# Expert blocks taken in turns from both halves of the sorted list, with weight rows left out where the buffer holds them

## The chip, the core and the metric

The kernel runs on one core of one Trainium2 chip. The metric is the device time of one execution in microseconds. Three runs of the kernel before gave a median of 6921.16 us (6917.35 to 6927.32).

## The reference, cut to what matters

One step of a decoder layer with 4096 prompt tokens and 8 x 4 sample tokens of width 1024: a combined projection, sparse attention beside a recurrent branch, an output projection, and then the mixture of experts that this change is about. Each token goes to its top 2 of 8 experts in the best of 4 groups, so there are 32 experts and 8256 pairs of token and expert:

```python
order = jnp.argsort(flat_e)
padded = (counts + MOE_BLOCK - 1) // MOE_BLOCK * MOE_BLOCK     # MOE_BLOCK = 128
dest = pad_start[e_sorted] + jnp.arange(m) - start[e_sorted]
def expert_block(args):
    xb, e = args                                               # 128 rows of one expert
    return (jax.nn.silu(xb @ exp_w_gate[e]) * (xb @ exp_w_up[e])) @ exp_w_down[e]
out = jax.ops.segment_sum(yb, slot_tok, num_segments=n_tok + 1)[:n_tok]
```

The pairs are sorted by expert and each expert's list is padded to a multiple of 128. The order in which the blocks are worked off doesn't change what is computed. All data are float32.

## The kernel before, in words

The kernel is a chain of phases: setup, `phase_ada`, `phase_project`, `phase_attend`, `phase_sample`, `phase_mix`, and then the three that the change touches or feeds, `phase_dispatch`, `phase_experts` and `phase_combine`. Each phase ends with a barrier of all engines. There is no planner: every engine has a program of its own, written by hand, and semaphores tie them together.

`phase_dispatch` works out where every pair goes. VectorE runs one chain (`Chain.link`: every instruction waits for the one before). From the counts `BASE` it finds the end of each expert's padded list (`end`), from that the slot of each pair (`DEST`, [128, 2, 33] int32). A slot is split into its lane (lowest 7 bits) and its block (`at_[:, 1, :]`), and 66 rounds of three one-hot instructions (`row`, `col`) with one matmul each turn this around into `TOK`, for each of the NB = 96 blocks the token of each lane. At last `be`, the expert of each block times 128, is found by comparing the 96 block starts with the 32 ends, and `WIDX` = `be` + partition number is, for each block, the row of the weights that each partition is to hold.

`phase_experts` runs the 96 blocks. The weights of an expert are 3 x 1 MB: 128 rows of 8 KB each in `ex_wg` (gate), `ex_wu` (up) and `ex_wd` (down); each has two buffers, and block b uses buffer b mod 2. The first six steps and the last ones are written out, and those between are a loop over pairs of steps. In step st:

- GpSimd (POOL) issues the indirect gathers in this order: `x` of block st+2 (lines 2149 to 2154); gate and up of block st+1, once TensorE's `gu` of block st-1 is done (line 2166); and down of block st+1, once `down` of block st-1 is done (line 2170). Before each of the first two it copies a column of `TOK` or `WIDX` into a small index tile (`ti`, `wi`).
- TensorE transposes `x` of block st+1 (`ex_pT`, line 2199), then runs the gate and up projections of block st (`ex_pg`, `ex_pu`, line 2208), which wait for the `x` transposed and for both gathers of `w`; then the down projection of block st-1 (`ex_pY`, line 2218) and the transposes of `g` of block st (`ex_pH`, line 2226).
- ScalarE copies `xT`, takes the sigmoid and evacuates `y`; VectorE forms gate times up and copies `hT`; SyncE stores the 512 KB of `y` to `ys` at the rows of the block (line 2182).

`phase_combine` gathers for every token its two rows of `ys` by `DEST`, and adds, scales and normalises them.

In the trace `ex_x`, `ex_wg` and so on are the tiles; `DMA_INDIRECT` on POOL is the issue of a gather.

Of the kernel before, what the change touches and what calls it, by code (L numbers as in the profile page):

```python
# [10 lines left out]
I32 = mybir.dt.int32  # L11
U32 = mybir.dt.uint32
ALU = mybir.AluOpType
# [4 lines left out]
P = 128  # L18
# [22 lines left out]
NE, EG, NG = 32, 8, 4  # L41
FE = 256
NB = (2 * (SEQ + SR) + NE * (P - 1)) // P
BISECT = 30


def wait(e, sem, v):

    if not (isinstance(v, int) and v <= 0):
        e.wait_ge(sem, v)  # L50
# [1975 lines left out]
def phase_dispatch(nc, A, S):  # L2026

    with ExitStack() as ctx:
        stage = ctx.enter_context(phase_end(nc))
        sb = lambda n, s, d=F32: ctx.enter_context(nc.sbuf_tensor(n, s, d))  # L2030
# [4 lines left out]
        J = 2 * T  # L2035
        io = sb("dp_io", [P, P], I32); lane = sb("dp_lane", [P, P], BF16); digit = sb("dp_digit", [P, 2, J], I32); at_ = sb("dp_at", [P, 2, J])
        row = sb("dp_row", [P, J, P], BF16); col = sb("dp_col", [P, J, 2, NB], BF16); pK = pb("dp_pK", [P, 2, NB])
        cmp_ = sb("dp_cmp", [P, NB, NE]); be = sb("dp_be", [P, NB]); part = sb("dp_part", [P, 1]); pi = sb("dp_pi", [P, 1], I32)
        names = "setup counters hot found own".split()
        s = {n: stage.semaphore("dp_" + n) for n in names}  # L2040
        DEST, TOK, WIDX = S["DEST"], S["TOK"], S["WIDX"]
        with nc.Block() as block:
# [18 lines left out]
            def _(e):  # L2061
                ch = Chain(e, s["own"])
# [15 lines left out]
                flat = DEST[:, :, :].rearrange("p k t -> p (k t)")  # L2078
                ch.link(e.tensor_scalar(digit[:, 0, :], flat, 127, None, ALU.bitwise_and))
                ch.link(e.tensor_scalar(digit[:, 1, :], flat, 7, None, ALU.arith_shift_right))  # L2080
                ch.link(e.tensor_copy(at_[:, :, :], digit[:, :, :]))
                ch.link(e.tensor_copy(lane[:, :], io[:, :]))
                ch.link(e.tensor_copy(part[:, :], pi[:, :]))
                for j in range(J):
# [6 lines left out]
                ch.link(e.tensor_tensor(cmp_[:, :, :], slots[:, :].unsqueeze(2).to_broadcast([P, NB, NE]), end[:, :].unsqueeze(1).to_broadcast([P, NB, NE]), ALU.is_ge))  # L2091
                ch.link(e.tensor_reduce(be[:, :], cmp_[:, :, :], AX.X, ALU.add))
                ch.link(e.tensor_scalar(be[:, :], be[:, :], float(NE - 1), float(P), ALU.min, ALU.mult))
                ch.link(e.tensor_scalar(WIDX[:, :], be[:, :], part[:, :], None, ALU.add))
                e.wait_ge(s["found"], 1)
                ch.link(e.tensor_copy(slots[:, :], pK[:, 1, :]))
                ch.link(e.scalar_tensor_tensor(TOK[:, :], pK[:, 0, :], float(P), slots[:, :], ALU.mult, ALU.add))
# [2 lines left out]
def phase_experts(nc, A, S):  # L2100

    with ExitStack() as ctx:
        stage = ctx.enter_context(phase_end(nc))
        sb = lambda n, s, d=F32: ctx.enter_context(nc.sbuf_tensor(n, s, d))
# [8 lines left out]
        TOK, WIDX = S["TOK"], S["WIDX"]  # L2113
        wgv = A["exp_w_gate"].rearrange("o e (p c) f -> (o e p) (c f)", c=DC)
        wuv = A["exp_w_up"].rearrange("o e (p c) f -> (o e p) (c f)", c=DC)
        wdv = A["exp_w_down"].rearrange("o e (p c) n -> (o e p) (c n)", c=FC)
# [16 lines left out]
        def pair(e, name, b, q, n):  # L2133

            if isinstance(b, int):
                wait(e, s[f"{name}{q}"], 16 * n * (b // 2 + 1) if b >= 0 else 0)
            else:
                e.wait_ge(s[f"{name}{q}"], b * (8 * n) + (16 * n - 8 * n * q))

        with nc.Block() as block:  # L2140
            @block.gpsimd
            def _(e):
                def body(st, par):
                    column = lambda ap, b: ap[:, b:b + 1] if isinstance(b, int) else ap[:, ds(b, 1)]
                    b = st + 2
                    if valid(b):
                        if not isinstance(b, int) or b >= 2:
                            pair(e, "x", b - 2, par, 1)
                        e.tensor_copy(ti[:, par:par + 1], column(TOK, b)).then_inc(s["ix0"], 1)
                        e.wait_ge(s["ix0"], b + 1)  # L2150
                        wait(e, s["T"], b - 1)
                        e.sem_inc(s["tick"], 1)
                        e.indirect_dma_start(out=x[:, par, :], out_offset=None, in_=S["h2"],
                                             in_offset=bass.IndirectOffsetOnAxis(ap=ti[:, par:par + 1], axis=0)).then_inc(s[f"x{par}"], 16)
                    b = st + 1
                    if valid(b):
                        q = 1 - par
                        if not isinstance(b, int) or b >= 2:
                            pair(e, "w", b - 2, q, 2)
                            pair(e, "d", b - 2, q, 1)  # L2160
                        e.tensor_copy(wi[:, q:q + 1], column(WIDX, b)).then_inc(s["ix1"], 1)
                        e.wait_ge(s["ix1"], b + 1)
                        wait(e, s["gu"], b - 1)
                        for dst, src in ((wg, wgv), (wu, wuv)):
                            e.sem_inc(s["tick"], 1)
                            e.indirect_dma_start(out=dst[:, q, :], out_offset=None, in_=src,
                                                 in_offset=bass.IndirectOffsetOnAxis(ap=wi[:, q:q + 1], axis=0)).then_inc(s[f"w{q}"], 16)
                        wait(e, s["down"], 2 * (b - 1))
                        e.sem_inc(s["tick"], 1)
                        e.indirect_dma_start(out=wd[:, q, :], out_offset=None, in_=wdv,  # L2170
                                             in_offset=bass.IndirectOffsetOnAxis(ap=wi[:, q:q + 1], axis=0)).then_inc(s[f"d{q}"], 16)
                steps(e, body)

            @block.sync
# [261 lines left out]
```

## Time and profile before

| | |
|---|---|
| median of 3 runs | 6921.16 us |
| profiled execution, its own time | 6920.14 us |
| its span | 6918.0 us |
| TensorE busy in the span | 6101.4 us (88%) |
| granted TensorE clock, mean | 0.952 |
| moved over HBM | read 552.07 MB, written 137.73 MB |
| experts' stage in the span | from about 5440 to 6700 us |

Busy times come from one profiled execution. Times in the trace are counted from the span's start. The granted clock is given in parts of full speed: 1.00 is 2.4 GHz and 0.50 is 1.2 GHz, and a value between them is the mean of a stretch that has both. "Idle before, <- releaser" says how long an engine had waited ahead of an instruction and which event ended that wait.

### The profile page before, as it was taken

Reading aid. Unit: us, or ns where it says so; the run is one execution under the profiler, and the core shown is the slowest. Engines: PE = TensorE matmul, PEld = TensorE weight load, DVE = VectorE, ACT = ScalarE, POOL = GpSimd, SP = SyncE. Lnnn points to the kernel's source line nnn. Section 1 sums busy time; section 2 is a strip of 40 time slices with the busy share of each in tenths; the row PEclk is TensorE's granted clock in tenths of the full one; section 3 lists DMA queues with packets and bytes.
Section 4 is the critical chain, followed back from the end, with each engine's and each line's share of the span. In section 5 each row is a group of like instructions: output and inputs, shape, how many; then the busy total and the mean of one; then the engine's idle time right before and its main releaser. Section 6 shows DMA issues by size and latency. Waiting matters only on the chain. (4 is left out here: it accounts for less than half of the span.)

```text
span 6918.0 us, 109075 instructions
## 1 busy us (share of the span) xinstructions
PE 6101.4 (88%) x36730; PEld 3804.3 (55%) x36730; DVE 4264.9 (62%) x9678; ACT 4095.4 (59%) x6372; POOL 1766.8 (26%) x4391
## 2 busy tenths in 40 slices
PE   7999997899999999999999999788998699999960
PEld 4888885334444444444444555374555466777640
DVE  2555554898988888899998986544666401011027
ACT  2555554898999998999999987222333112222125
POOL 0111110442311223333333322101111133333235
PEclk9999999999999999999999999879999799999985
DMA  3121111000000000000000000543332488888888
GB/s 136 46 46 48 45 39 31 8 8 8 4 6 7 6 6 6 7 7 9 9 9 8 8 9 9 190 165 105 103 104 94 167 330 316 333 338 336 304 303 311
DMA packets 282653, 695.52 MB, mean 101 GB/s; under 512 B 105733, under 2 KB 151813, under 8 KB 242228
## 3 DMA queue, kind: packets, MB, share of 16 engines
q0 software_dynamic: 68256, 424.70, 16.6%
q1 hardware_dynamic: 210770, 252.20, 11.1%
q10 hardware_dynamic: 3172, 12.86, 0.5%
q8 instruction: 247, 4.05, 0.2%
q14 instruction: 208, 1.70, 0.1%
HBM read 552.07 MB, written 137.73 MB: 100 GB/s over the span
## 5 line engine op out<-in xcount | busy, mean ns | idle before, releaser
L1110 DVE TENSOR_SCALAR_CACHE_REDUCE at_junk<-at_key,at_thr 128x1376 int8<-128x1376 f32 (+50 forms) x990 | 1483.7, 1507 | 56.1 <-POOL at_thr L872 30.0
L906 ACT ACTIVATE at_junk<-at_key,at_thr 128x1056 int8<-128x1056 f32 (+48 forms) x990 | 1106.9, 1121 | 74.6 <-POOL at_thr L872 54.2
L1169 DVE CUSTOM_DVE_ANT_0 at_sm<-at_pS,at_drop 128x512 f32<-128x512 f32 (+3 forms) x1136 | 715.0, 646 | 117.3 <-PE at_pS L996 115.5
L996 PE MATMUL at_pS<-keep_KT,at_q 64*128 64x512 f32 (+3 forms) x2304 | 613.5, 609 | 90.3 <-DVE at_mx L1169 86.9
L1027 PEld LDWEIGHTS at_pT<-keep_ident,at_sm 128*128 128x128 f32 x4224 | 459.7, 142 | 394.8 <-issue 359.7
L955 ACT ACTIVATE at_pt_sb<-at_pT 128x1024 f32<-128x1024 f32 (+2 forms) x576 | 547.7, 951 | 156.0 <-PE at_pT L1027 153.5
L1027 PE MATMUL at_pT<-keep_ident,at_sm 128*128 128x128 f32 x4224 | 588.1, 281 | 6.7 <-ACT at_sm L948 3.6
L2261 DVE TENSOR_TENSOR ex_gu<-ex_pg,ex_sg 128x256 f32<-128x256 f32 x96 | 40.8, 425 | 893.4 <-ACT ex_sg L2243 893.4
L1038 PE MATMUL at_pO<-at_pt_sb,keep_V 128*64 128x128 f32 x8448 | 590.8, 280 | 0.7 <-DVE at_oT L1182 0.7
L862 POOL TENSOR_SCALAR at_kk<-at_cnt_act 128x1 f32<-128x1 f32 x960 | 234.8, 245 | 1391.2 <-ACT at_junk L906 1282.3
L1007 PE MATMUL at_pD<-keep_IKT,at_iq 32*128 32x512 f32 (+3 forms) x2060 | 553.1, 613 | 9.4 <-ACT at_relu L930 8.6
L930 ACT ACTIVATE at_relu<-at_pD 128x1024 f32<-128x1024 f32 (+3 forms) x515 | 491.1, 954 | 68.7 <-PE at_pD L1007 64.2
L1038 PEld LDWEIGHTS at_pO<-at_pt_sb,keep_V 128*64 128x64 f32 x8448 | 451.4, 137 | 104.8 <-issue 104.8
L604 PE MATMUL pj_ptm<-keep_w_in,pj_hT 128*128 128x355 f32 (+1 forms) x1584 | 478.4, 462 | 0.0
L628 PE MATMUL pj_pcm<-pj_hT,keep_w_in 128*128 128x128 f32 x4224 | 477.1, 275 | 0.0
L628 PEld LDWEIGHTS pj_pcm<-pj_hT,keep_w_in 128*128 128x128 f32 x4224 | 474.4, 192 | 0.2
L2208 PE MATMUL ex_pg<-ex_wg,ex_xT 128*128 128x256 f32 x1536 | 383.7, 407 | 95.3 <-DMA ex_wu<-in_exp_w_up,ex_wi 87.6
L871 POOL TENSOR_SCALAR at_delta<-at_cnt_dve,at_kk 128x1 f32<-128x1 f32 x960 | 310.3, 323 | 587.3 <-DVE at_junk L1110 547.3
L2243 ACT ACTIVATE ex_sg<-ex_pg 128x256 f32<-128x256 f32 x96 | 36.8, 383 | 707.3 <-PE ex_pu L2208 707.3
L945 ACT ACTIVATE at_sm<-at_sm,at_negm 128x512 f32<-128x512 f32 (+22 forms) x256 | 427.3, 1670 | 0.7 <-DVE at_negm L1176 0.6
L872 POOL TENSOR_SCALAR at_thr<-at_delta,at_thr 128x1 f32<-128x1 f32 x960 | 375.7, 391 | 90.1
L604 PEld LDWEIGHTS pj_ptm<-keep_w_in,pj_hT 128*128 128x128 f32 x1584 | 297.8, 190 | 165.6 <-issue 0.5
(449 smaller groups left out, 10381.3 us busy)
## 6 DMA issues: line engine op xcount, KB each, us to landing
scratch_ys<-ex_y SPq DMA_DIRECT2D x96, 512.0 KB, 2.6
scratch_x<-mx_x SPq DMA_DIRECT2D x33, 512.0 KB, 6.4
scratch_h<-mx_h SPq DMA_DIRECT2D x33, 512.0 KB, 2.6
cb_x<-scratch_x SPq DMA_DIRECT2D x33, 512.0 KB, 5.5
pj_x<-in_x_prompt SPq DMA_DIRECT2D x32, 512.0 KB, 3.4
sa_V<-in_ada_w SPq DMA_DIRECT2D x8, 2048.0 KB, 11.5
mx_x<-in_x_prompt SPq DMA_DIRECT2D x32, 512.0 KB, 5.5
out_y_prompt<-cb_out SPq DMA_DIRECT2D x32, 512.0 KB, 4.6
```

The source lines that it names most:

```text
L604: last = e.matmul(ptm[:, n, 0:hi - lo], hT[:, t % 2, k, :], w[:, k, lo:hi], start=k == 0, stop=k == DC - 1)
L628: last = e.matmul(pcm[:, c // RC, c % RC, :], w[:, k, C_XR + c * P:C_XR + (c + 1) * P], hT[:, t % 2, k, :], start=k == 0, stop=k == DC - 1)
L906: e.activation(junk[:, used(t, at.start, at.stop)], src[:, at], ACT.Sign, bias=bias, scale=-1.0, accum_out=cA[:, x:x + 1]).then_inc(sem("c ...
L930: e.activation(r[:, n % 3, :, 0:w], (pS if bank(n) else pD)[:, :, 0:w], ACT.Relu).then_inc(s["relu"], 1)
L945: last = e.activation(row, row, ACT.Exp, bias=negm[:, n % 2, kv:kv + 1], scale=-1.0, accum_out=den[:, n % 8, kv, 0:1])
L955: e.activation(PTs[:, m % 2, :, 0:w], pT[:, :, 0:w], ACT.Copy).then_inc(s["evac"], 1)
L996: last = e.matmul(pS[:, kv, 0:w], Q[rows, t % 4, p, :], KT[rows, c * CUT:c * CUT + w], start=True, stop=True)
L1007: last = e.matmul((pS if bank(n) else pD)[:, k, 0:w], IQ[rows, t % 4, hh, :, :].rearrange("p g n -> p (g n)"), IKT[rows, c * CUT:c * CUT + ...
L1027: last = e.transpose(pT[:, kv, j:j + P], sm[:, kv, at + j:at + j + P], ident)
L1038: last = e.matmul(pO[HD * kv:HD * kv + HD, 0:P], V[:, k, HD * kv:HD * kv + HD], PTs[:, m % 2, kv, j:j + P], start=k == 0, stop=k == TILE[t])
L1110: e.tensor_scalar(junk[:, used(t, 0, N)], src[:, 0:N], value, None, ALU.is_ge, ALU.add, accum_out=cD[:, x:x + 1]).then_inc(sem("found", t), 1)
L1169: e.tensor_tensor_reduce(sm[:, kv, at:at + w], pS[:, kv, 0:w], gone, -HD ** -0.5, -NEG, ALU.add, ALU.min, mx[:, pair(t, p) % 2, kv, c:c + ...
```

## The change

The blocks keep their contents, but they are numbered in another order. The sorted list of 96 blocks is cut into halves; block b of the first half becomes block 2b, block 48 + b of the second half becomes 2b + 1. Since block number mod 2 picks the buffer, each buffer gets the blocks of one half in sorted order. `at_[:, 1, :]` and with it `TOK` and `DEST` are renumbered, and `WIDX` is written in the new order.

In `WIDX` the entry is raised by `BEYOND` = 2^20 where the block's expert is the one of the block before it in the same half, except on the 16 partitions p for which p & 7 equals p >> 4 (0, 8, 17, 25, 34, 42 and so on). The three weight gathers get `bounds_check=NE * P - 1, oob_is_err=False`: a row number above 4095 is skipped, and the row of the buffer stays as it is. The 16 rows are loaded every time, with the values that the buffer already holds.

```diff
+BEYOND = 1 << 20
@@ phase_dispatch
+        lane8 = sb("dp_lane8", [P, 2], I32); skip = sb("dp_skip", [P, 1]); late = sb("dp_late", [P, J]); again = sb("dp_again", [P, NB])
@@
                 ch.link(e.tensor_copy(at_[:, :, :], digit[:, :, :]))
+                ch.link(e.tensor_scalar(late[:, :], at_[:, 1, :], float(NB // 2), 1.0 - NB, ALU.is_ge, ALU.mult))
+                ch.link(e.scalar_tensor_tensor(at_[:, 1, :], at_[:, 1, :], 2.0, late[:, :], ALU.mult, ALU.add))
+                ch.link(e.scalar_tensor_tensor(flat, at_[:, 1, :], float(P), at_[:, 0, :], ALU.mult, ALU.add))
+                ch.link(e.tensor_scalar(lane8[:, 0:1], pi[:, :], 7, None, ALU.bitwise_and))
+                ch.link(e.tensor_scalar(lane8[:, 1:2], pi[:, :], 4, None, ALU.arith_shift_right))
+                ch.link(e.tensor_tensor(skip[:, :], lane8[:, 0:1], lane8[:, 1:2], ALU.not_equal))
+                ch.link(e.tensor_scalar(skip[:, :], skip[:, :], float(BEYOND), None, ALU.mult))
@@
-                ch.link(e.tensor_scalar(WIDX[:, :], be[:, :], part[:, :], None, ALU.add))
+                ch.link(e.memset(again[:, :], 0.0))
+                for h in range(2):
+                    at = slice(h * NB // 2 + 1, (h + 1) * NB // 2)
+                    ch.link(e.tensor_tensor(again[:, at], be[:, at], be[:, at.start - 1:at.stop - 1], ALU.is_equal))
+                ch.link(e.tensor_scalar(again[:, :], again[:, :], skip[:, :], part[:, :], ALU.mult, ALU.add))
+                turns = lambda b: b.rearrange("p (h j) -> p h j", h=2)
+                ch.link(e.tensor_tensor(WIDX[:, :].rearrange("p (j h) -> p h j", h=2), turns(be[:, :]), turns(again[:, :]), ALU.add))
@@ phase_experts, GpSimd
-                            e.indirect_dma_start(out=dst[:, q, :], out_offset=None, in_=src,
+                            e.indirect_dma_start(out=dst[:, q, :], out_offset=None, in_=src, bounds_check=NE * P - 1, oob_is_err=False,
@@
-                        e.indirect_dma_start(out=wd[:, q, :], out_offset=None, in_=wdv,
+                        e.indirect_dma_start(out=wd[:, q, :], out_offset=None, in_=wdv, bounds_check=NE * P - 1, oob_is_err=False,
```

## Rows read from the trace of the kernel before

**Rows 1.** The page: span in 40 slices, queues, two DMA issues.
```profile
PE   7999997899999999999999999788998699999960
PEclk9999999999999999999999999879999799999985
DMA  3121111000000000000000000543332488888888
...
q0 software_dynamic: 68256, 424.70, 16.6%
...
scratch_ys<-ex_y SPq DMA_DIRECT2D x96, 512.0 KB, 2.6
```

**Rows 2.** Windows: projection, dispatch, experts and two stretches of it, combine.
```profile
core 0: us, PE busy (x) PEld busy (x) DVE busy (x) ACT busy (x) POOL busy (x), PEclk, DMA share, GB/s
150.00:250.00 100.00, 100.00 (x638) 82.88 (x637) 57.61 (x163) 56.88 (x129) 15.48 (x23) 1.00 0.16 44
5385.00:5440.00 55.00, 22.49 (x66) 6.82 (x66) 53.16 (x224) 0.00 (x0) 0.32 (x2) 0.50 0.01 1
5455.00:6700.00 1245.00, 1146.86 (x4784) 862.16 (x4784) 122.30 (x288) 247.63 (x382) 392.70 (x564) 0.97 0.86 321
5955.00:6055.00 100.00, 94.56 (x404) 70.83 (x404) 11.04 (x26) 20.81 (x32) 33.45 (x48) 1.00 0.90 337
6455.00:6555.00 100.00, 88.62 (x349) 66.45 (x348) 8.92 (x21) 18.21 (x28) 29.28 (x42) 0.91 0.84 306
6700.00:6918.00 218.00, 0.00 (x0) 0.00 (x0) 160.81 (x132) 110.19 (x132) 119.17 (x166) 0.50 0.89 321
```

**Rows 3.** Timeline of TensorE: start us, us, instruction, [idle before <- releaser].
```profile
6033.77 3.72 PE L2208 MATMUL ex_pg<-ex_wg,ex_xT 128*128 128x256 f32 x16 [0.31 <-DMA ex_wu<-in_exp_w_up,ex_wi]
...
6451.76 3.62 PE L2208 MATMUL ex_pu<-ex_wu,ex_xT 128*128 128x256 f32 x16
...
6461.85 5.41 PE L2208 MATMUL ex_pg<-ex_wg,ex_xT 128*128 128x256 f32 x16 [1.92 <-DMA ex_wu<-in_exp_w_up,ex_wi]
6467.09 3.62 PE L2208 MATMUL ex_pu<-ex_wu,ex_xT 128*128 128x256 f32 x16
6475.10 3.62 PE L2208 MATMUL ex_pg<-ex_wg,ex_xT 128*128 128x256 f32 x16
6478.56 3.62 PE L2208 MATMUL ex_pu<-ex_wu,ex_xT 128*128 128x256 f32 x16
6491.47 6.53 PE L2208 MATMUL ex_pg<-ex_wg,ex_xT 128*128 128x256 f32 x16 [4.74 <-DMA ex_wu<-in_exp_w_up,ex_wi]
```

**Rows 4.** Tiles ex_wu, then ex_ti (the x gathers): who waited, landing.
```profile
  PE ex_pg L2208: 87.6, 59
...
DMA to landing us min/median/max: 6.2/8.4/10.2
...
DMA to landing us min/median/max: 4.4/6.5/11.9
```

**Rows 5.** Timeline of TensorE: first up matmuls of block 1 and of block 95.
```profile
5470.66 0.59 PE L2208 MATMUL ex_pu<-ex_wu,ex_xT 128*128 128x256 f32 x2
...
6683.60 0.60 PE L2208 MATMUL ex_pu<-ex_wu,ex_xT 128*128 128x256 f32 x2
```

**Rows 6.** Timeline of POOL, one undisturbed step.
```profile
6459.62 0.93 POOL L2170 DMA_INDIRECT ex_wd<-in_exp_w_down,ex_wi  x1 [5.22 <-PE ex_pY L2218]
6461.58 0.96 POOL L2153 DMA_INDIRECT ex_x<-scratch_h,ex_ti  x1 [0.83 <-POOL ex_ti L2149]
6463.58 0.96 POOL L2166 DMA_INDIRECT ex_wg<-in_exp_w_gate,ex_wi  x1 [0.83 <-POOL ex_wi L2161]
6464.84 0.94 POOL L2166 DMA_INDIRECT ex_wu<-in_exp_w_up,ex_wi  x1 [0.30 <-issue]
6474.95 0.94 POOL L2170 DMA_INDIRECT ex_wd<-in_exp_w_down,ex_wi  x1 [9.17 <-PE ex_pY L2218]
```

**Rows 7.** Tile cb_ya: the dearest gathers on POOL (ns min/median/max).
```profile
L2319 POOL DMA_INDIRECT cb_ya<-scratch_ys,keep_DEST x33: 933/1827/1897, 6700.5 to 6887.5; - x33
```

**Rows 8.** Timeline of dispatch: the chain on VectorE, its end, and POOL's start.
```profile
5395.11 0.20 DVE L2079 TENSOR_SCALAR dp_digit<-keep_DEST 128x66 int32<-128x66 int32 x1
5395.34 0.20 DVE L2080 TENSOR_SCALAR dp_digit<-keep_DEST 128x66 int32<-128x66 int32 x1
5395.57 0.23 DVE L2081 CAST dp_at<-dp_digit 128x132 f32<-128x132 int32 x1
...
5438.99 0.26 DVE L2097 SCALAR_TENSOR_TENSOR keep_TOK<-dp_pK,dp_slots 128x96 int32<-128x96 f32 x1
5440.20 0.19 POOL L2149 COPY ex_ti<-keep_TOK 128x1 int32<-128x1 int32 x1 [54.69 <-POOLq L78]
```

## The prediction

> **What bounds the kernel now.** I read the page first [rows 1]: TensorE is busy for 88% of the span, but its row of the slices stays at nines only until the last quarter; there the DMA row, near zero for the middle of the kernel, rises to eights. The change touches three stages of that quarter, so the windows come next [rows 2]. Dispatch (5385 to 5440) is VectorE alone: 53.2 of 55 us busy. The experts' stage (5455 to 6700) has TensorE busy for 1146.9 of 1245 us and the DMA engines at 0.86 of their time, 321 GB/s, so both are near their limit and the page cannot say which waits for which. The combine (6700 to 6918) has no TensorE work, DMA at 0.89.
>
> The timeline of TensorE tells the two apart [rows 3]. A block that waits for nothing goes through gate, up, down, the transposes of g and of the next x with no gap, and its up projection starts 11.47 us after the one before (6467.09 to 6478.56). A block that waits does so in one place, ahead of its first gate matmul, and for one thing, the gather of `ex_wu`: 1.92 us at 6461.85, 4.74 at 6491.47. The waits sum to 87.6 us in 59 places [rows 4]; the one of 4.38 us before the first block is start-up and stays. Where the wait is short the sixteen gate matmuls then take 3.72 us (waits of 0.31 to 0.98); after 1.92 they take 5.41 and after 4.74 they take 6.53, against 3.62 without a wait. The granted clock agrees: 1.00 (2.4 GHz) in a stretch where waits are short, 0.91, so partly the lower level of 1.2 GHz, in the stretch with the long ones [rows 2]. A wait over about 2 us therefore costs some 1.7 us more than itself. Of the 95 starts 22 lie within 0.01 us of 11.46, and 15 lie 15.3 or more apart, as 6451.76 and 6467.09 [rows 3] (first and last block in [rows 5]).
>
> So this stage is TensorE's, plus the late weights. From the up projection of block 1 at 5470.66 to that of block 95 at 6683.60 [rows 5] are 1212.9 us for 94 steps, 12.90 each. At 11.46 they would be 1077.2. **135.7 us** is all that faster weights can give back.
>
> **Why the weights are late.** The POOL timeline [rows 6] shows the order: down gather of block b (it waits for TensorE's down projection of block b-2), x gather, then gate and up gathers of block b+1. From the down gather to the up gather are 5.2 us (6459.62 to 6464.84). The next down gather is the one at 6474.95, and the gate matmuls that need the up rows start at 6475.10 [rows 3, 6], 0.15 us behind it. In a step of 11.46 the up gather has 11.46 - 5.2 + 0.15 = 6.4 us to land. It lands in 6.2 to 10.2 us, median 8.4 [rows 4]: on average 2 us late from an undisturbed cadence; the following block then has those 2 us more and is on time. This is the alternation of long and short steps.
>
> **The change, part by part.** *The skipped rows.* The blocks are sorted by expert. Taken in turns from both halves, each buffer sees only one half, in order, so a gather moves all 128 rows only where an expert begins: at most 32 + 1 times, whatever the routing. Routing the given inputs by the reference gives every expert at least one block (84 real ones, the 12 spare ones counted to the last expert) and a cut between two experts: 32 full loads, 64 with 16 rows of 128. In the new order 7 full loads follow directly on another full one (one is the pair 0 and 1 that fills the buffers), 24 follow on a light one. The other 16 rows are 128 KB instead of 1 MB; per block the mean falls from 4 MB to 1 + 3 x (32 + 64/8)/96 = 2.25 MB, and at 321 GB/s [rows 2] from some 13 us to 7.3, below 11.46.
>
> *A light block* (64): its up gather moves an eighth of a megabyte. No row shows such a gather. The nearest one is x, 0.5 MB, 4.4 us at least to land [rows 4], which is under 6.4; that is the upper bound, 2.6 us (the plain store of `ex_y`, [rows 1]) the lower one. With either no wait is left: cost 0.
>
> *A full block after a light one* (24): gate and up still move 2 MB, but the down gather ahead of them is light, 0.88 MB or 2.9 us of traffic less. The up gather then should land near the lower end of its 6.2 to 10.2 [rows 4]. Bounds for the wait are 0 (6.2 us) and 2.0 (8.4, nothing gained, with 1.7 on top where it crosses 2 us). I take 6.9, a wait of 0.5, because the best cases of the trace already had all of the traffic and still came in at 6.2: 24 x 0.5 = 12 us. Too short to lower the clock.
>
> *A full block after a full one* (6 besides the filling): as now. An average block pays 135.7 / 94 = 1.44 us, an isolated late one 15.3 - 11.46 = 3.9. I take 1.9: 11 us.
>
> The Trainium skill ("DMA: Bandwidth & Descriptors", Anatomy of one DMA) fits a gather with 2.0 us plus its bytes at 436 GB/s, so 4.4 us for 1 MB, and an up gather behind a gate gather issued 1.27 us earlier would land after 5.5 us; by this estimate the 24 waits would be 0 and the result 12 us lower. The trace does not agree: no 1 MB gather landed in under 6.2 us.
>
> *The check against the bound* on 288 gathers. A gather holds POOL for 0.96 or 0.94 us [rows 6]. POOL has time: in the undisturbed step it waits 5.2 us for TensorE. The trace has no checked gather. Lower bound 0; upper bound the dearest gather of the trace, the combine's, 1.83 us at the median against 0.93 [rows 7], so 0.9 more. The operands and the 128 row numbers stay the same, and the combine's dear ones run beside large VectorE work, which this stage lacks (VectorE 122 of 1245 us); I take 0, and keep the rest as a rival. If POOL's cover were gone, three dearer gathers would lie between the wait for `down` and the landing of the up rows.
>
> *Dispatch.* Seven small VectorE instructions are added ahead of the 66 one-hot rounds, five behind them in place of one, net 11. They lie in one chain on the engine that alone sets this stage, and experts start only behind it [rows 8]. Such links come 0.23 us apart (5395.11, 5395.34, 5395.57): 11 x 0.23 = **2.6 us** more, bounds 2.1 (0.19 each) and 3.3 (0.3).
>
> *The order of the blocks* moves rows of `ys` and the entries of `DEST`; the combine gathers by row in any case, with the same bytes. The x gathers, the stores and TensorE's work stay. TensorE at full load keeps its clock: granted 1.00 with TensorE busy for 100 of 100 us in the projection [rows 2]. Nothing else is late next: ScalarE and VectorE wait for TensorE in every step.
>
> **The sum.** -135.7 + 12 + 11 + 2.6 = -110 us. The profiled execution took 6920.1 (span 6918.0), 1.0 under the median of 6921.2, so the forecast is 6920.1 - 110.1 = 6810, or **6811** beside the median.
>
> **Rivals.** *A: what is still loaded is still late.* If full loads after light ones keep their latency, because it is that of two back-to-back gathers and not of the traffic ahead, each of the 30 meets an undisturbed cadence and pays up to 3.9 us: 117 us, result 6921.2 - 135.7 + 117 + 2.6 = 6905; at 2.0 each it is 60 us and 6848. For it: steps that wait less than the landing's median suggests are those after a late one. Against: DMA share of 0.86 with all 4 MB, so traffic counts. *B: slower.* The check makes the gathers dearer on POOL by d each, and 3d lie between `down` and the up rows. Full blocks then wait 0.5 + 3d, 1.7 more once over 2; light ones 3d - 2.0 if they land in 4.4 us. From d = 0.7 this eats the gain (30 x 4.3 + 64 x 0.1 = 135 us); at d = 0.9 it is 30 x 4.9 + 64 x 0.7 = 192 us and the result 6921.2 - 135.7 + 192 + 2.6 = 6980. For it: a gather twice as dear exists [rows 7]. Against: POOL's 5.2 us of waiting, and an operation that compares 128 numbers. *C: it doesn't do what it says.* Skipped rows keep their place in the transfer (moved elsewhere or emitted empty at full cost): 6921.2 + 2.6 = 6924.
>
> **How the numbers follow.** Forecast 0.72, its own range 6785 (no wait left but start-up: -135.7 + 2.1, rounded) to 6838 (the 24 waits at 1.5). A 0.14, spread from 6838 to 6905; B 0.09; C 0.05. The range 6784 to 6872 takes in the forecast and some 0.09 of A. A measurement of this kernel tells 0.2%, 14 us, from no change: faster 0.72 + 0.13 = 0.85, same 0.01 + 0.05 = 0.06, slower 0.09.
>
> **What would show it.** In the profile of the changed kernel: up projections 11.46 us apart in some 60 of 95 steps; waits of TensorE for `ex_wu` down from 87.6 to some 25 us, in about 30 places; the granted clock of the stage 0.99 or 1.00; the software queue's bytes down by 64 x 3 x 0.92 = 176 MB of 425 [rows 1]; the stage some 113 us shorter, dispatch 2.6 longer, the combine the same. Rival A shows as 30 waits of 2 us or more; B as gathers over 1.5 us on POOL; C as an unchanged DMA share. The prediction fails if the light gather lands later than 6.4 us, or if something of the step other than the weights is late at 11.46.

## The result

The changed kernel took 6871.57 us (median of 4 runs, 6865.29 to 6878.94) beside 6922.65 for the kernel before: a ratio of 0.9933, 95% interval 0.9915 to 0.995. It is faster by some 51 us, less than half of the 110 that were forecast; the time lies at the upper end of the range, 0.4 us inside it, and is that of rival A. Run once more, beside e9, e10 and e4 again, it took 6881.03 against 6917.31 (0.9943, 0.9926 to 0.9959), 36 us less. What was expected of that run:

> The changed kernel as it stands, run beside the next three on one chip, since stages ahead of the experts differ by up to 20 us between executions. 6872 (6862 to 6882); its experts' stage again 84 us over the floor between the up projections of blocks 1 and 95.

### The profile after

From the page of the changed kernel: the slices, the software queue and the line of all DMA packets. They answer [rows 1].

```profile
PE   6999998899999999999999989798999699999960
...
PEclk9999998999999999999999999889999799999985
DMA  3121111000000000000000000452333255557558
...
DMA packets 282654, 519.45 MB, mean 76 GB/s; under 512 B 127237, under 2 KB 173317, under 8 KB 263732
...
q0 software_dynamic: 68256, 248.63, 10.7%
```

The software queue moved 424.70 MB and moves 248.63 now, 176 less, as worked out. In the experts' stage the DMA row falls from eights to fives and a seven (its last eight is the combine). The number of packets in the queue is the same 68256 as before. The bytes here are those of the packets: the page's line of HBM traffic does not follow the skipped rows, it reads 552.07 MB in both kernels and in e6.

The windows of the changed kernel: dispatch, experts' stage, a stretch of it with long waits, combine. They answer [rows 2].

```profile
core 0: us, PE busy (x) PEld busy (x) DVE busy (x) ACT busy (x) POOL busy (x), PEclk, DMA share, GB/s
5391.00:5449.00 58.00, 22.51 (x66) 6.88 (x66) 55.31 (x235) 0.00 (x0) 0.32 (x2) 0.50 0.01 1
5455.00:6656.00 1201.00, 1132.04 (x4800) 856.32 (x4798) 122.25 (x288) 250.98 (x385) 415.50 (x572) 0.98 0.55 188
...
6440.00:6540.00 100.00, 91.99 (x378) 68.92 (x377) 10.19 (x24) 20.52 (x32) 31.70 (x45) 0.95 0.54 188
6656.00:6874.00 218.00, 0.00 (x0) 0.00 (x0) 160.82 (x132) 110.19 (x132) 119.35 (x166) 0.50 0.88 321
```

The DMA engines are busy for 0.55 of the stage instead of 0.86. The combine takes 218 us as before. Yet the granted clock of the stage is 0.98 and not 1.00, and TensorE still waits. This is who waited for the tile `ex_wu`, and how long its gathers took to land, in the changed kernel; it answers [rows 4]:

```profile
  PE ex_pg L2223: 55.7, 27
...
DMA to landing us min/median/max: 3.4/4.2/9.9
```

The waits fell from 87.6 us in 59 places to 55.7 in 27, start-up among them, not to 25. Most of the waits are gone and those that are left are long. Here is one of them, ahead of block 19, a full block behind a light one, on the timeline of TensorE in the changed kernel (columns as in [rows 3]):

```profile
5691.78 1.06 PE L2214 MATMUL ex_pT<-keep_ident,ex_x 128*128 128x128 f32 x8
5695.59 5.40 PE L2223 MATMUL ex_pg<-ex_wg,ex_xT 128*128 128x256 f32 x16 [2.75 <-DMA ex_wu<-in_exp_w_up,ex_wi]
5700.82 3.62 PE L2223 MATMUL ex_pu<-ex_wu,ex_xT 128*128 128x256 f32 x16
```

The same step on the timeline of POOL, which answers [rows 6]:

```profile
5681.13 0.98 POOL L2185 DMA_INDIRECT ex_wd<-in_exp_w_down,ex_wi  x1 [5.05 <-PE ex_pY L2233]
5683.22 0.98 POOL L2168 DMA_INDIRECT ex_x<-scratch_h,ex_ti  x1 [0.90 <-POOL ex_ti L2164]
...
5685.29 1.02 POOL L2181 DMA_INDIRECT ex_wg<-in_exp_w_gate,ex_wi  x1 [0.90 <-POOL ex_wi L2176]
5686.61 0.99 POOL L2181 DMA_INDIRECT ex_wu<-in_exp_w_up,ex_wi  x1 [0.30 <-issue]
5692.59 0.98 POOL L2185 DMA_INDIRECT ex_wd<-in_exp_w_down,ex_wi  x1 [4.99 <-PE ex_pY L2233]
```

The up gather goes out at 5686.61 and its rows are there 8.9 us later, at 5695.5. Undisturbed, the gate matmuls would follow the transposes at 5692.7: it had 6.1 us and needed 8.9, and the wait of 2.75 us then cost 5.40 - 3.62 = 1.8 us of slower matmuls as well.

Stages ahead of dispatch differ by up to 23 us from one execution to the next (dispatch begins between 5381 and 5404 in the profiles), so all experiments are compared in one measure as well: the time from the start of the up projection of block 1 to that of block 95, less 94 steps of 11.46 us (1077.2). I call it the excess. It is read from one profiled execution of each kernel; the two kernels that were profiled twice differ by 3.7 and 1.6 us between their profiles, so differences of a few us say nothing.

| kernel | timed, us | ratio to before (95%) | up projections of blocks 1 and 95 start at | excess, us |
|---|---|---|---|---|
| before | 6922.65 | | 5470.66, 6683.60 | 135.7 |
| the change | 6871.57 | 0.9933 (0.9915 to 0.995) | 5478.54, 6639.84 | 84.1 |
| the change again | 6881.03 | 0.9943 (0.9926 to 0.9959) | 5492.97, 6658.02 | 87.8 |
| e1 order and check, all rows | 6961.81 | 1.0072 (1.0053 to 1.0092) | 5469.95, 6704.61 | 157.4 |
| e7 check alone | 6945.42 | 1.0056 (1.0039 to 1.0073) | 5473.62, 6710.18 | 159.3 |
| e2 skip in sorted order | 6884.49 | 0.9956 (0.9944 to 0.9968) | 5492.39, 6670.60 | 101.0 |
| e6 all blocks light | 6791.48 | 0.9825 (0.9807 to 0.9842) | 5488.55, 6565.76 | 0.0 |
| e8 up gather of 16 rows | 6820.45 | 0.9869 (0.9846 to 0.9891) | 5480.97, 6588.45 | 30.2 |
| e9 numbers copied first | 6862.98 | 0.9918 (0.9889 to 0.9947) | 5483.46, 6629.28 | 68.6 |
| e3 x behind gate and up | 6849.71 | 0.9899 (0.9876 to 0.9922) | 5483.05, 6615.67 | 55.4 |
| e4 gate and up early | 6809.20 | 0.9848 (0.9825 to 0.9871) | 5487.02, 6576.16 | 11.9 |
| e4 again | 6799.88 | 0.9834 (0.9811 to 0.9856) | 5469.44, 6560.21 | 13.5 |
| e5 before, gate and up early | 6922.45 | 1.0012 (1.0 to 1.0024) | 5478.06, 6686.95 | 131.6 |
| e10 sorted skip, early | 6847.33 | 0.9903 (0.9876 to 0.993) | 5469.09, 6609.52 | 63.2 |

Read block by block from the starts of the up projections, the 84.1 us of the change are 79.8 in the 24 full blocks behind a light one (3.3 each, a mean wait of 2.24 us; in 12 of the 24 the gate matmuls ran over 4 us), 4.5 in the 6 full blocks behind a full one, and nothing (-0.3) in the 64 light ones. The routing was as worked out: the waits over 2 us stand at the 24 places alone.

### The profile page after: what moved, and what is told of

Its sections match the earlier page's. It is cut to its first block and busy times, and to the rows that moved or that the text cites. A ratio compares the mean times of both kernels' runs of the same rounds, so it can differ in the third digit from the quotient of the medians.

```text
span 6874.5 us, 109374 instructions
## 1 busy us (share of the span) xinstructions
PE 6092.7 (89%) x36730; PEld 3796.5 (55%) x36730; DVE 4267.3 (62%) x9689; ACT 4096.6 (60%) x6372; POOL 1783.2 (26%) x4391
## 2 busy tenths in 40 slices
DMA packets 282654, 519.45 MB, mean 76 GB/s; under 512 B 127237, under 2 KB 173317, under 8 KB 263732
## 3 DMA queue, kind: packets, MB, share of 16 engines
q0 software_dynamic: 68256, 248.63, 10.7%
q10 hardware_dynamic: 3172, 12.86, 0.5%
HBM read 552.07 MB, written 137.73 MB: 100 GB/s over the span
## 5 line engine op out<-in xcount | busy, mean ns | idle before, releaser
L2223 PE MATMUL ex_pg<-ex_wg,ex_xT 128*128 128x256 f32 x1536 | 371.8, 398 | 61.1 <-DMA ex_wu<-in_exp_w_up,ex_wi 55.7
```

## The experiments

After the result the theories were these. **Theory 1**: a full load is late by its own two megabytes and its place on POOL; what went ahead of it hardly matters. **Theory 2**: the traffic around it makes it late, so light neighbours make it cheap (the prediction's view). **Theory 3**: the check makes the gathers late.

### e6: is 11.46 us the floor?

```diff
-                ch.link(e.memset(again[:, :], 0.0))
+                ch.link(e.memset(again[:, :], 1.0))
                 for h in range(2):
-                    at = slice(h * NB // 2 + 1, (h + 1) * NB // 2)
-                    ch.link(e.tensor_tensor(again[:, at], be[:, at], be[:, at.start - 1:at.stop - 1], ALU.is_equal))
+                    ch.link(e.memset(again[:, h * NB // 2:h * NB // 2 + 1], 0.0))
```

> The changed kernel with its order of issue, but every block after the first of each half moves only its 16 rows (the others compute with the weights that lie in the buffer, so this is a leave-out of the weight traffic). It is the floor of the stage: all three theories of the full load say that no block waits, 11.46 in every step, the 84 us over the floor gone: 6787 (6780 to 6797). A stage longer than that would mean that the light loads or the check cost time by themselves.

6791.48 us, excess 0.0, 91 of 94 steps at 11.46 or 11.47. The floor of the forecast holds, with the longer dispatch, and light loads cost nothing. All that is missing sits in the full ones.

### e1 and e7: what the order and the check cost by themselves

e1 changes one number; e7 is the kernel before with the bound and nothing else.

```diff
-                ch.link(e.tensor_scalar(skip[:, :], skip[:, :], float(BEYOND), None, ALU.mult))
+                ch.link(e.tensor_scalar(skip[:, :], skip[:, :], 0.0, None, ALU.mult))
```

```diff
-                            e.indirect_dma_start(out=dst[:, q, :], out_offset=None, in_=src,
+                            e.indirect_dma_start(out=dst[:, q, :], out_offset=None, in_=src, bounds_check=NE * P - 1, oob_is_err=False,
...
-                        e.indirect_dma_start(out=wd[:, q, :], out_offset=None, in_=wdv,
+                        e.indirect_dma_start(out=wd[:, q, :], out_offset=None, in_=wdv, bounds_check=NE * P - 1, oob_is_err=False,
```

> The change with its order, its added instructions and its checked gathers, but with the raise set to 0, so that every gather moves all 128 rows. Theory 1 (a full load is late by its own two megabytes: the up gather lands 8.7 us after its issue, whatever went ahead of it, and has 6.4 us): this is the kernel before with the longer dispatch, all 96 blocks full, +2.7 us, 6925 (6918 to 6932); waits for ex_wu near 88 us; full up gathers land at a median of 8.4 to 8.7. Theory 3 (it is the check that makes the gathers late, 0.05 us each on POOL in the changed kernel and perhaps more up to the landing): slower than before by the waits that this adds, over 6935, with landings over 9. If the order of the blocks alone gave the gain, it would be near 6872.

> The kernel before with the bound check on its three weight gathers and nothing else; no row is ever out of bounds. It splits the 24 us by which the experts' stage and dispatch were longer in the run with the new order and the check but all rows moved. If the check is the cause: a gather holds POOL 0.05 us longer, so 0.15 to 0.2 us of the 6.4 us that the up gather has are gone, in a stage where nearly every second block waits: up to 94 x 0.2 = 19 us, 6940, the waits over 2 us more than 15. If the order of the blocks is the cause (other neighbours in HBM, other alternation): within 3 us of the kernel before.

e1: 6961.81 us, slower than before by 0.72%. e7: 6945.42, slower by 0.56%. e1 missed: theory 1 had put it at 6925, and it lies over the 6935 named for theory 3; e7 is a little over the 6940 expected if the check is the cause. Their excess is nearly the same, 157.4 and 159.3 us against 135.7, and the intervals of their ratios overlap, so the order of the blocks by itself shows neither gain nor cost; **the check costs 0.56% where every block is full**. Tiles `ex_wg` and `ex_wu` in e7, then who waited for `ex_wu` there (ns min/median/max for the gathers):

```profile
L2166 POOL DMA_INDIRECT ex_wg<-in_exp_w_gate,ex_wi x96: 1011/1016/1030, 5448.4 to 6693.5; - x96
...
L2166 POOL DMA_INDIRECT ex_wu<-in_exp_w_up,ex_wi x96: 987/991/1002, 5449.8 to 6694.8; - x96
...
  PE ex_pg L2208: 101.0, 61
```

Unchecked the two issues held POOL for 0.96 and 0.94 us [rows 6], checked for 1.02 and 0.99. From the down gather to the up gather are now 5.4 to 5.5 us (5681.13 to 5686.61 above) where they were 5.2, so every up gather has 0.2 to 0.3 us less. The waits grow from 87.6 to 101.0 us, and more of them cost clock: the gate matmuls ran over 4 us in 20 blocks instead of 15. Landings are at 8.7 us at the median, as in e1, against 8.4 before, and not over 9, so theory 3 as the main cause falls: the check is a small part, mostly by its time on POOL.

### e2: the skipped rows without the new order

```diff
-                ch.link(e.tensor_scalar(late[:, :], at_[:, 1, :], float(NB // 2), 1.0 - NB, ALU.is_ge, ALU.mult))
-                ch.link(e.scalar_tensor_tensor(at_[:, 1, :], at_[:, 1, :], 2.0, late[:, :], ALU.mult, ALU.add))
-                ch.link(e.scalar_tensor_tensor(flat, at_[:, 1, :], float(P), at_[:, 0, :], ALU.mult, ALU.add))
...
-                for h in range(2):
-                    at = slice(h * NB // 2 + 1, (h + 1) * NB // 2)
-                    ch.link(e.tensor_tensor(again[:, at], be[:, at], be[:, at.start - 1:at.stop - 1], ALU.is_equal))
+                ch.link(e.tensor_tensor(again[:, 2:NB], be[:, 2:NB], be[:, 0:NB - 2], ALU.is_equal))
...
-                turns = lambda b: b.rearrange("p (h j) -> p h j", h=2)
-                ch.link(e.tensor_tensor(WIDX[:, :].rearrange("p (j h) -> p h j", h=2), turns(be[:, :]), turns(again[:, :]), ALU.add))
+                ch.link(e.tensor_tensor(WIDX[:, :], be[:, :], again[:, :], ALU.add))
```

> The skipped rows without the new order: blocks in sorted order, a block's rows are skipped where the block two before it, the last one in its buffer, has the same expert. By the routing 50 of 96 blocks are then full, 12 of them after a light one and 37 after a full one. Theory 1: the 12 pay 3.3 us each as in the changed kernel, the 37 stand in unbroken runs and pay 1.4 on the average as in the kernel before: 40 + 52 = 92 us over the floor of 11.46 per step, 8 more than the changed kernel: 6880 (6868 to 6892). Theory 2 (the other traffic makes a full load late, so one with light neighbours would be cheap): 12 x 0.5 + 52 = 58, 26 less than the changed kernel: 6846.

6884.49 us, excess 101.0; expected by theory 1 were 6880 and 92. The 12 full blocks behind a light one hold 39.2 us of it, 3.3 each as in the change, so theory 2 falls here: light neighbours don't make a full load cheap. Their up gathers land after 8.3 us at the median, the 36 behind a full one after 8.9, so at most 0.6 us hang on the neighbour. These 36, all beyond block 1, hold 62.5 us, 1.7 each and not 1.4. In this issue order the turns are worth 13 to 17 us of excess.

### e8: half of the pair's bytes

```diff
+                            n = 16 if dst is wu and (not isinstance(b, int) or b >= 2) else P
-                            e.indirect_dma_start(out=dst[:, q, :], out_offset=None, in_=src, bounds_check=NE * P - 1, oob_is_err=False,
+                            e.indirect_dma_start(out=dst[0:n, q, :], out_offset=None, in_=src, bounds_check=NE * P - 1, oob_is_err=False,
-                                                 in_offset=bass.IndirectOffsetOnAxis(ap=wi[:, q:q + 1], axis=0)).then_inc(s[f"w{q}"], 16)
+                                                 in_offset=bass.IndirectOffsetOnAxis(ap=wi[0:n, q:q + 1], axis=0)).then_inc(s[f"w{q}"], 16)
```

> The changed kernel with the up gathers cut to 16 partitions from block 2 on (the up projection then uses rows that lie in the buffer; the up weights are left out). Gate and down gathers as in the change, the same 32 full blocks. Theory 1: a full load is late because the gate and up gathers together are 2 MB; with 1 MB the last row lands 3.1 us sooner (1.05 MB at 340 GB/s): full gate gathers land some 6.4 us after their issue with 7.7 to go, no waits, 6790 (6782 to 6800). If a full gather is late by something fixed in itself (its 128 descriptors, the check), the waits stay near 2 us in 24 places: 6860.

6820.45 us (two executions), excess 30.2, where 6790 and no waits were expected. The gate gather of a full block lands 6.4 us after its issue, as expected. But the up gather behind it, with 16 rows, still lands 6.8 us after its own (median of the 24; 8.7 in the change), 1.7 us after the gate's, and its wait falls from 2.24 to 0.75 us and not to nothing. Theory 1 holds in its direction; of the 3.1 us that the megabyte should have been worth only 1.9 came off. What holds a gather that follows a full one for the rest isn't settled.

### e9: a small dose of earlier issue

```diff
+                    b = st + 1
+                    if valid(b):
+                        q = 1 - par
+                        if not isinstance(b, int) or b >= 2:
+                            pair(e, "w", b - 2, q, 2)
+                            pair(e, "d", b - 2, q, 1)
+                        e.tensor_copy(wi[:, q:q + 1], column(WIDX, b)).then_inc(s["ix1"], 1)
                     b = st + 2
                     if valid(b):
                         if not isinstance(b, int) or b >= 2:
                             pair(e, "x", b - 2, par, 1)
...
                     b = st + 1
                     if valid(b):
                         q = 1 - par
-                        if not isinstance(b, int) or b >= 2:
-                            pair(e, "w", b - 2, q, 2)
-                            pair(e, "d", b - 2, q, 1)
-                        e.tensor_copy(wi[:, q:q + 1], column(WIDX, b)).then_inc(s["ix1"], 1)
                         e.wait_ge(s["ix1"], b + 1)
```

> The changed kernel with the copy of the weight rows' numbers moved ahead of the copy for x, so that the gate and up gathers no longer wait for it behind the x gather: they go out some 1.1 us earlier, nothing else moves and x stays ahead of them. A dose between none and the early issue. Theory 1 (landing fixed at 8.7 us, 6.1 us to go in the changed kernel, and a wait of over 2 us also halves the clock for a while): the mean wait of the 24 full blocks falls from 2.2 to 1.2 us and none is long enough for the clock: 24 x 1.25 + 5 = 35 us over the floor in place of 84: 6823 (6815 to 6835). If the wait cost only its own length, without the clock, it would be 84 - 24 x 1.1 = 58 and 6846.

This missed: 6862.98 us, 18 under the change run beside it where 49 were expected, and an excess of 68.6, not 35. Two things were wrong in the expectation. The pair went out 0.7 us earlier, not 1.1 (the up gather has 6.8 us until the next down gather, 5556.59 to 5563.35 on POOL, against 6.0 in the change). And the landing was not fixed: in the seven full blocks behind light ones where the record shows it, its median was 9.2 us; in the same seven it was 8.2 and 8.6 in the two profiles of the change. The x gather now stood 0.8 us closer ahead (1.3 us before the gate gather instead of 2.1). So the mean wait fell by 0.4 us, to 1.82. Theory 1 needs this correction, which e3 below bears out: half a megabyte of x directly ahead does push the pair back; a down gather that is over 5 us ahead does not, or hardly.

### e3: x behind the pair

The block of the x gather (`b = st + 2` down to its issue) moves from ahead of the pair to between up and down:

```diff
-                    b = st + 2
-                    if valid(b):
-                        if not isinstance(b, int) or b >= 2:
-                            pair(e, "x", b - 2, par, 1)
...
                                                 in_offset=bass.IndirectOffsetOnAxis(ap=wi[:, q:q + 1], axis=0)).then_inc(s[f"w{q}"], 16)
+                    b = st + 2
+                    if valid(b):
+                        if not isinstance(b, int) or b >= 2:
+                            pair(e, "x", b - 2, par, 1)
...
+                    b = st + 1
+                    if valid(b):
+                        q = 1 - par
                         wait(e, s["down"], 2 * (b - 1))
```

> The changed kernel with one move on POOL: the x gather is issued behind the gate and up gathers instead of ahead of them, so these go out 2.0 us earlier after the down gather. Nothing else differs. Theory 1: full up gathers still land 8.7 us after their issue, but now have 8.4 us: the 24 waits fall from 2.2 us to some 0.3 and no longer lower the clock, 84 us over the floor become 10 to 20: 6803 (6796 to 6815). Theory 2: the landing itself falls too, below 8, since the half megabyte of x no longer runs ahead of the pair. Theory 4 (the waits are at their place by chance of the step, and what else is late there comes up): 6860 or more.

6849.71 us, excess 55.4, where 6803 and 10 to 20 were expected. The waits of the stretch from block 2 on (waiting work, releaser: us in all, times, longest):

```profile
PE ex_pT L2217 <- DMA ex_x<-scratch_h,ex_ti: 42.6, 30, 2.2
```

The sign of theory 2 did appear: with x no longer ahead, the up gathers of the 24 landed after 7.6 us at the median (7.1 to 8.3) instead of 8.7. The traffic directly ahead of the pair is worth about 1 us; that of the down gather further ahead is not. The weights are no longer what is late. The x gather is: it stands behind two megabytes now, its rows are wanted 0.9 us sooner than the weights, and each full block behind a light one still costs 1.9 us. The wait has changed its place.

### e4: gate and up as early as their buffer is free

```diff
-                    b = st + 1
+                    b = st + 2
                     if valid(b):
-                        q = 1 - par
+                        q = par
                         if not isinstance(b, int) or b >= 2:
                             pair(e, "w", b - 2, q, 2)
...
+                    b = st + 1
+                    if valid(b):
+                        q = 1 - par
                         wait(e, s["down"], 2 * (b - 1))
```

> The changed kernel with the gate and up gathers of block b issued as soon as the gate and up projections of block b-2 are done, ahead of the down gather that waits for the down projection: some 6 us earlier than in the changed kernel. Theory 1: no full load is late any more, except in the run of five full blocks in a row (4 MB per 11.46 us are more than the 340 GB/s of the busiest stretches): the 84 us become 0 to 8: 6790 (6783 to 6800). If something else of the step is late at 11.46 us, it shows here as waits for other tiles and a time over 6810.

> The changed kernel with early issue once more, beside the changed kernel on the same chip: 6809 (6800 to 6818), 62 us under the change, its stage 12 us over the floor, nearly all of it in the five full blocks in a row.

6809.20 and, run again, 6799.88 us, where 6790 and then 6809 were expected: 0.9834 of the kernel before (0.9811 to 0.9856), and 81 us under the change on the same chip. The excess is 11.9 and 13.5, of which the full blocks behind a full one hold 10.5 and 10.7; the 24 behind a light one hold 0.5 and 0.6. The load of block 8, a full one behind a light one, in e4: its up gather on the timeline of POOL, and the down gather that follows it there:

```profile
5553.39 0.99 POOL L2181 DMA_INDIRECT ex_wu<-in_exp_w_up,ex_wi  x1 [0.30 <-PE ex_pY L2236]
5554.69 0.99 POOL L2188 DMA_INDIRECT ex_wd<-in_exp_w_down,ex_wi  x1 [0.30 <-issue]
```

and its gate matmuls on the timeline of TensorE:

```profile
5565.61 3.62 PE L2226 MATMUL ex_pg<-ex_wg,ex_xT 128*128 128x256 f32 x16
```

The waits of e4 from block 2 on (waiting work, releaser: us in all, times, longest):

```profile
PE ex_pT L2217 <- DMA ex_x<-scratch_h,ex_ti: 9.6, 8, 2.1
```

and the window of the same stretch (columns as in [rows 2]):

```profile
5490.00:6570.00 1080.00, 1070.29 (x4656) 813.52 (x4656) 118.73 (x280) 242.47 (x373) 403.31 (x556) 1.00 0.59 201
```

The up gather has 12.2 us (5553.39 to 5565.61) instead of 6.1. Full up gathers behind light ones still land 8.9 us after their issue (median of the 7 recorded; 9.1 for all 24 in the second run), so nothing became faster; there is only room for it. TensorE is busy for 1070.3 of 1080 us and the granted clock is 1.00. The cause of the missing 80 us is thereby shown: with the same bytes in the same blocks they are gone, so it was the time between issue and need of the lone full loads.

### e5 and e10: is it then the issue order alone?

e5 puts the same early issue on the kernel before, e10 on e2.

> The kernel before, with the early issue of the gate and up gathers alone: no new order, no check, no skipped rows, 4 MB per block. If the waits of the kernel before came only from the late issue, early issue alone gives all of them back: steps of 11.46, 6921 - 135 = 6786. Theory 1 says that both limits stand close together: with early issue the stage turns into one bound by traffic, 4.19 MB per block at the 340 GB/s of the busiest stretches, 12.3 us a step: 94 x 0.9 = 82 us over the floor in place of 136: 6868 (6855 to 6885).

> Skipped rows in sorted order (50 full blocks, 37 of them directly behind a full one) with the early issue of the gate and up gathers: what the new order is worth once no full load is late by its issue. Theory 1 with the traffic limit: full blocks in a row move 4 MB each, and the kernel before with early issue took 12.86 us a step there; 37 x 1.4 = 52 us over the floor, the 12 after a light one nothing: 1129 us from block 1 to 95 against 1089 in the new order with early issue; 6850 (6840 to 6862). If early issue alone settles it and the order is worth nothing, it is near 6809.

e5: 6922.45 us, 1.0012 (1.0 to 1.0024), excess 131.6. Early issue alone gives nothing at all, where I expected 54 us of it and 6868. Its window from block 2 on:

```profile
5490.00:6640.00 1150.00, 1051.64 (x4470) 790.17 (x4469) 113.23 (x267) 231.47 (x356) 372.50 (x537) 1.00 0.85 326
```

and two of its waits, from 5500 to 6640 us (columns as in e3), with one round on the timeline of POOL:

```profile
POOL ex_wi L2161 <- DMA ex_wd<-in_exp_w_down,ex_wi: 555.3, 88, 7.8
...
PE ex_pT L2202 <- DMA ex_x<-scratch_h,ex_ti: 97.7, 86, 2.9
...
6001.12 0.18 POOL L2161 COPY ex_wi<-keep_WIDX 128x1 int32 x1 [6.43 <-DMA ex_wd<-in_exp_w_down,ex_wi]
...
6004.64 0.94 POOL L2173 DMA_INDIRECT ex_wd<-in_exp_w_down,ex_wi  x1 [0.30 <-issue]
...
6013.69 0.18 POOL L2161 COPY ex_wi<-keep_WIDX 128x1 int32 x1 [6.06 <-DMA ex_wd<-in_exp_w_down,ex_wi]
```

TensorE's waits have moved to x, in 86 places, and a step takes (6686.95 - 5478.06) / 94 = 12.86 us: 4.19 MB at 326 GB/s, the rate of the kernel before (325 in the same stretch). It is tempting to call this the traffic's own bound, but e5 does not show it: the kernel before moved 337 GB/s in a stretch of 100 us [rows 2], and the early issue brought a wait of its own. POOL copies the row numbers of the next pair into an index tile that a down gather still uses, and so it waits, in 88 places, until that gather has landed. From the copy to the issue of the down gather are 3.5 us, from there to its landing and the next copy 9.05: together a step of 12.6 us, here one after the other. Which of the two holds the step, the rate or this loop, no run separates. The same wait stands in e4 (315.1 us in 93 places), where two of three down gathers are light and these land after 4.0 us at the median, and there it costs next to nothing outside the full blocks in a row. e10: 6847.33 us for an expected 6850, excess 63.2, of which 63.1 in the full blocks directly behind full ones and 0.2 in the 12 behind a light one. So with early issue the new order is worth 50 us of excess (63.2 against 13.5 on the same chip), about three times what it was worth without: taking the halves in turns spreads the full loads, and that pays only once a lone full load is hidden.

## Why the prediction was right and wrong

**Right**: what bounds the kernel (late `ex_wu` rows, 135.7 us over the floor); the floor (e6: 0.0 over it); the count and places of the full loads; light blocks at no cost; the bytes (176 MB less); 64 of 94 steps at the floor where some 60 were expected; dispatch, over which POOL waited 54.69 us before [rows 8] and 57.40 now, +2.7 for +2.6; the combine. POOL's start in the changed kernel, on its timeline:

```profile
5449.22 0.19 POOL L2164 COPY ex_ti<-keep_TOK 128x1 int32<-128x1 int32 x1 [57.40 <-POOLq L79]
```

**Wrong, and this is the whole miss**: the term "a full block after a light one", 24 x 0.5 = 12 us, measured 79.8. Three sizes went into it.
- *The landing.* I put it at 6.9 us, on the ground that the traffic of the light down gather comes off the 8.4 of before. It is 8.7, the same as with the full down gather of e1. The trace before held the numbers: down gathers landed after 7.0 us at the median, and an up gather goes out 5.2 us after the down gather, so the down rows were in 1.8 us after the up issue. A light up gather lands in 3.75 us at the median in the change, so the down traffic was over before the up rows could be in, as far as medians tell, and taking its bytes out gave nothing in the change (at most 0.6 us by e2). What was directly ahead, the x gather, did count (e3, e9), and it stayed. The support that I cited, that the best cases "still came in at 6.2", was one block, whose up gather went out 3.2 us behind its gate gather instead of 1.3; the next best landed after 7.7.
- *The clock.* Waits of about 0.5 us leave the gate matmuls at 3.72. With 2.24 us at the mean, 12 of the 24 blocks lost clock as well: what the gate matmuls took over 3.62 adds up to 22.7 us of the 84.
- *The check.* I took 0; it took 0.2 to 0.3 us from the 6.4 that an up gather has, which left 6.1. In the change that is, as an estimate, 24 x 0.3 = 7 us, and some of the clock; in a kernel with only full blocks it is 0.56%. The bound of 0.9 us per gather was far off, the direction of rival B right.

The full blocks behind a full one cost 4.5 us for an expected 11. Together -135.7 + 84.1 + 2.7 = -48.9 us; between the two spans the rest of the 43.5 is 6.3 us more ahead of dispatch, which is the scatter of the earlier stages, and 1 us less before block 1. Three sums of the prediction are off by little: 11 x 0.23 is 2.5, and by their own terms the ends of the forecast's range are 6788 and 6835, not 6785 and 6838. That the time still fell inside the stated range is owed to the room given to rival A; the repeat, 6881.03, lies beyond it.

**The rivals.** A came true at 3.3 us per block (its upper price was 3.9), and in the main for the reason that it named: the latency of two gathers back to back (e8: without seven eighths of the second one the 24 blocks pay 1.1 us each). It had 0.14. The argument against it was that a DMA share of 0.86 shows that traffic counts. Traffic directly ahead counts (x: about 1 us of the landing, by e3 and e9); that of the down gather further ahead, which the change took away, was worth next to nothing. Whether the rate bounds the stage when all rows are moved stays open (e5). C did not happen, and B only in the small.

The Trainium skill ("DMA: Bandwidth & Descriptors", Anatomy of one DMA) was weighed with 2.0 us plus bytes at 436 GB/s. These runs speak against it once more, and more strongly: a gather of 128 KB, an estimate of 2.3 us by that fit, landed in 3.4 us at best and 3.75 at the median, and a full pair took 1.3 + 8.7 = 10.0 us from its first issue, where the estimate by the fit is 1.3 + 5.5 = 6.8. For the small gather part of the difference may be its 112 skipped rows, which stay in the queue as packets (below).

## What to carry to other kernels

When a transfer is late, compare two numbers before its bytes are cut: how long it takes from issue to landing when it is alone, and how long it has between issue and need; fewer bytes elsewhere could help here only as far as they were still moving when its own started. Fewer bytes alone gave 51 and 36 us, earlier issue alone nothing (e5), and both together 109 and 117 (e4 and its repeat): an edit that is worth nothing by itself can be worth much behind another. And when an issue is moved earlier, look at what it waits for in its new place, as POOL does for the index tile in e5. A rare late transfer costs more than its wait, since the wait can lower TensorE's clock (5.40 us instead of 3.62 behind a wait of 2.75).

## What the runs showed of the hardware

- A skipped row is still a packet. The queue has 68256 packets before and after; of all packets those under 512 bytes rose from 105733 to 127237, by 21504 = 64 light blocks x 3 gathers x 112 skipped rows. The line of the page of the kernel before:

```profile
DMA packets 282653, 695.52 MB, mean 101 GB/s; under 512 B 105733, under 2 KB 151813, under 8 KB 242228
```

- It fits this that a light gather with its 112 skipped rows lands in 3.75 us at the median and a gather of 16 partitions, of which mostly 2 rows move, in 2.8, 2.4 at best (light blocks of e8). How much of this is the empty packets was not taken apart.
- A bound check costs 0.05 us per gather on POOL (0.96 to 1.02 and 0.94 to 0.99) whether or not a row is skipped.
- Whether a wait costs clock is not told by its length alone: in e9 one wait of 1.86 us was followed by gate matmuls of 5.41 us, and others of 2.58 and 2.74 by 3.72.
